# The head of a two-layer encoder kernel: order of loads, presets, first projection and first statistics

### What does this kernel compute?

```python
def _rmsnorm(x, g, eps=EPS):
    xf = x.astype(jnp.float32)
    y = xf * lax.rsqrt(jnp.mean(xf * xf, axis=-1, keepdims=True) + eps)
    return (y * g.astype(jnp.float32)).astype(x.dtype)
...
    h = x
    for l in range(DEPTH):
        lam_init = 0.8 - 0.6 * math.exp(-0.3 * l)
        u = _rmsnorm(h, g_mix[l])
        z = u @ w_in[l]

        c_q = _rmsnorm(z[..., OFF_CQ:OFF_CKV], g_q[l])
        c_kv = _rmsnorm(z[..., OFF_CKV:OFF_KR], g_kv[l])
        k_rope = _rope(z[..., OFF_KR:OFF_DQ], cos, sin)
...
        h = h + jnp.concatenate([o_mla, o_diff], axis=-1) @ w_out[l]

        u = _rmsnorm(h, g_mlp[l])
        h = h + jnp.square(jax.nn.relu(u @ w_up[l])) @ w_down[l]

    return _rmsnorm(h, g_final)
```

### What was edited?

SyncE issues the load of weight block 0 first, then the four of x, then block 1; the presets go to VectorE's queue. TensorE runs 16 transposes of the identity ahead of its first work. u is made straight from the turned x in PSUM, which now uses six banks: ScalarE makes the high parts, VectorE the low ones, and the copies to h follow behind. The high part of weight block 1 is made on GpSimd. TensorE takes the cq0 products of tiles 0 and 1 before it turns tiles 4 and 5, and those of tiles 2 and 3 before it turns 6 and 7; cq0's products with low u come last, cq1 after cq0, then ckv0, and the first statistics follow ckv0 where they preceded it. The splits of blocks 4 (kr) and 5 move ahead of the first statistics on ScalarE and VectorE. In the diff, the body of load (unchanged code that moved) and the reindented lines of TensorE's loop, now under `if l:`, are left out.

```diff
@@ -252,6 +252,7 @@
         bank = [ctx.enter_context(nc.psum_tensor(f"bank{b}", [P, SEQ], F32)) for b in range(8)]
         MISC_BANK, SC_BANKS, TR_BANKS, DV_BANKS = bank[5], bank[2:5], bank[6:8], [bank[2], bank[3], bank[6], bank[7]]
 
+        X_BANKS = [bank[b] for b in (4, 5, 6, 7, 2, 3, 4, 5)]
         Y_BANKS = ([bank[b] for b in (4, 6, 7, 0)], [bank[b] for b in (1, 2, 3, 5)])
         per_layer, counters = {}, []
 
@@ -300,6 +301,7 @@
         x_in = [once(f"x_in{j}") for j in range(KD // 2)]
         c_in, g_in, lam_in, consts_made = once("c_in"), once("g_in"), once("lam_in"), once("consts_made")
         xt_done, gt_done, gt_copied = once("xt_done"), once("gt_done"), once("gt_copied")
+        h_left, h_right = once("h_left"), once("h_right")
         lam_e, lam_m, lam_done = once("lam_e"), once("lam_m"), once("lam_done")
         gh_made, yt_done, y_left, y_right, y_out = (once(n) for n in ("gh_made", "yt_done", "y_left", "y_right", "y_out"))
 
@@ -404,49 +406,54 @@
 
         @block.sync
         def _(sp):
-            for sem in counters:
-
-                sp.sem_inc(sem, per_layer[id(sem)] - (2 if any(sem is f for f in bank_free[0:4]) else 0))
+            def load(l, b):
+
...
+                sp.dma_start(dst, src).then_inc(stage_full[s], 16)
+
+            load(0, 0)
             for j in range(KD // 2):
                 sp.dma_start(xin[:, :, j * 2 * P:(j + 1) * 2 * P],
                              x[0].rearrange("(t p) d -> p t d", p=P)[:, :, j * 2 * P:(j + 1) * 2 * P]).then_inc(x_in[j], 16)
+            load(0, 1)
             for l in layers(sp):
-                for b, (name, i) in enumerate(BLOCKS):
-                    if l == 0 and b == 2:
+                for b in range(STAGES if l == 0 else 0, NBLK):
+                    if l == 0 and b == RING:
                         sp.dma_start(consts[:, :], cst).then_inc(c_in, 16)
-                    s, last = STAGE[b], previous(b, STAGE)
+                    last = previous(b, STAGE)
 
                     sp.wait_ge(w_hi_made, val(w_hi_made, l, last + 1))
                     sp.wait_ge(w_lo_made, val(w_lo_made, l, last + 1))
...
-                    sp.dma_start(dst, src).then_inc(stage_full[s], 16)
+                    load(l, b)
             for tt in range(TT):
 
                 sp.wait_ge(y_left, tt + 1)
@@ -467,6 +474,11 @@
             for side, (a, b) in enumerate(((lam_q1, lam_q2), (lam_k1, lam_k2))):
                 pool.dma_start(lam_r[0:2, side, :], a).then_inc(lam_in, 16)
                 pool.dma_start(lam_r[2:4, side, :], b).then_inc(lam_in, 16)
+
+            pool.wait_ge(*staged(0, 1))
+            pool.wait_ge(*block_used(0, previous(1)))
+            pool.wait_ge(w_hi_made, val(w_hi_made, 0, 1))
+            nc.gpsimd.tensor_copy(w_hi[:, SLOT[1], :], stage[:, STAGE[1], :]).then_inc(w_hi_made, 1)
 
             def power(l, m, k, dst):
 
@@ -603,13 +615,6 @@
                 nc.scalar.activation(t[0], tmp_s[:, 0, :], ACT.Copy).then_inc(o_hi_made, 1)
 
 
-            for j in range(1, KD, 2):
-                act.wait_ge(xt_done, j + 1)
-                nc.scalar.activation(h[:, j, :], bank[j % 4][:, :], ACT.Copy).then_inc(bank_free[j % 4], 1)
-            for b in range(2):
-                split(0, b)
-            act.wait_ge(gt_copied, 1)
-
             def stream(l, j):
 
                 act.wait_ge(*stream_ready(l, j))
@@ -624,17 +629,50 @@
                                      ).then_inc(u_hi_made, 1)
                 square(l, j, h[:, j, :])
 
-            for j in range(KD):
-                stream(0, j)
+            def first_high(j):
+
+                act.wait_ge(xt_done, j + 1)
+                nc.scalar.activation(u_hi[:, j, :], X_BANKS[j][:, :], ACT.Copy, scale=cols(g_cols, G_MIX + j, 0, KD)
+                                     ).then_inc(u_hi_made, 1)
+
+            def first_copy(j):
+
+                act.wait_ge(u_lo_made, val(u_lo_made, 0, j + 1))
+                nc.scalar.activation(h[:, j, :], X_BANKS[j][:, :], ACT.Copy).then_inc(h_left, 1)
+
+            split(0, 0)
+            act.wait_ge(gt_copied, 1)
+            for j in range(4):
+                first_high(j)
+            first_copy(0)
+            first_copy(1)
+            for j in range(4, KD):
+                first_high(j)
+            act.wait_ge(h_left, 2)
+            square(0, 0, h[:, 0, :])
+            square(0, 1, h[:, 1, :])
+            first_copy(4)
+            act.wait_ge(w_hi_made, val(w_hi_made, 0, 2))
+            split(0, 2)
+            first_copy(2)
+            first_copy(3)
+            act.wait_ge(h_left, 5)
+            for n, j in enumerate((4, 2, 3)):
+                square(0, n + 2, h[:, j, :])
+            split(0, 3)
+            for j in range(5, KD):
+                act.wait_ge(h_right, j - 4)
+                square(0, j, h[:, j, :])
+            split(0, RING)
+            split(0, RING + 1)
             for l in layers(act):
                 if l == 0:
-                    for b in range(2, RING):
-                        split(0, b)
                     act.wait_ge(lam_e, 1)
                     nc.scalar.activation(lam_s[:, 1:2], lam_s[:, 0:1], ACT.Exp).then_inc(lam_e, 1)
 
                 for k, use in enumerate(LATENT_USES):
-                    split(l, k + RING)
+                    if l or k >= 2:
+                        split(l, k + RING)
                     if use == "kr":
                         act.wait_ge(proj_done, val(proj_done, l, USE[use] + 1))
                         nc.scalar.activation(krf[0:2 * ROPE, :], bank[BANK[use]][2 * ROPE:4 * ROPE, :], ACT.Copy
@@ -903,18 +941,6 @@
                                                ).then_inc(u_lo_made, 1)
 
 
-            for j in range(0, KD, 2):
-                dve.wait_ge(xt_done, j + 1)
-                nc.vector.tensor_copy(h[:, j, :], bank[j % 4][:, :]).then_inc(bank_free[j % 4], 1)
-                if j == 0:
-                    dve.wait_ge(gt_done, 1)
-                    nc.vector.tensor_copy(g_cols[:, :], bank[6][:, 0:G_ROWS]).then_inc(gt_copied, 1)
-            dve.wait_ge(lam_in, 64)
-            nc.vector.tensor_tensor_reduce(lam_r[:, 0, :], lam_r[:, 0, :], lam_r[:, 1, :], 1.0, 0.0, ALU.mult, ALU.add,
-                                           lam_s[:, 0:1]).then_inc(lam_e, 1)
-            for b in range(2):
-                split(0, b)
-
             def stream(l, j):
 
                 if l < DEPTH:
@@ -924,13 +950,43 @@
                                                    ).then_inc(u_lo_made, 1)
                 add_square(l, j, j == 0)
 
+            def first_low(j):
+
+                dve.wait_ge(u_hi_made, val(u_hi_made, 0, j + 1))
+                nc.vector.scalar_tensor_tensor(out=u_low(j), in0=X_BANKS[j][:, :], scalar=cols(g_cols, G_MIX + j, 0, KD),
+                                               in1=u_hi[:, j, :].bitcast(F32), op0=ALU.mult, op1=ALU.subtract
+                                               ).then_inc(u_lo_made, 1)
+
+            def first_copy(j):
+
+                nc.vector.tensor_copy(h[:, j, :], X_BANKS[j][:, :]).then_inc(h_right, 1)
+
+            for sem in counters:
+
+                dve.sem_inc(sem, per_layer[id(sem)])
+            dve.wait_ge(gt_done, 1)
+            nc.vector.tensor_copy(g_cols[:, :], bank[1][:, 0:G_ROWS]).then_inc(gt_copied, 1)
+            split(0, 0)
+            dve.wait_ge(gt_copied, 1)
             for j in range(KD):
-                stream(0, j)
+                first_low(j)
+            split(0, 1)
+            first_copy(5)
+            add_square(0, 0, True)
+            add_square(0, 1, False)
+            split(0, 2)
+            first_copy(6)
+            first_copy(7)
+            for n in range(2, KD):
+                add_square(0, n, False)
+            split(0, 3)
+            dve.wait_ge(lam_in, 64)
+            nc.vector.tensor_tensor_reduce(lam_r[:, 0, :], lam_r[:, 0, :], lam_r[:, 1, :], 1.0, 0.0, ALU.mult, ALU.add,
+                                           lam_s[:, 0:1]).then_inc(lam_e, 1)
+            split(0, RING)
+            split(0, RING + 1)
             for l in layers(dve):
                 chain[0] = 0
-                if l == 0:
-                    for b in range(2, RING):
-                        split(0, b)
 
                 stat_col(l, MISC_AT["mix_c"], D_MODEL, EPS)
                 stat_row(l, MISC_AT["mix_b"], rb[:, :])
@@ -1274,34 +1331,74 @@
 
 
             pe.wait_ge(consts_made, 4)
+            for i in range(16):
+                nc.tensor.transpose(bank[7][:, 0:P], ident[:, :], ident[:, :])
             pe.wait_ge(g_in, 96)
-            nc.tensor.transpose(bank[6][:, 0:G_ROWS], g_rows[0:G_ROWS, :], ident[0:G_ROWS, 0:G_ROWS]).then_inc(gt_done, 1)
-            for j in range(KD):
+            nc.tensor.transpose(bank[1][:, 0:G_ROWS], g_rows[0:G_ROWS, :], ident[0:G_ROWS, 0:G_ROWS]).then_inc(gt_done, 1)
+
+            def first_turn(j):
+
                 pe.wait_ge(x_in[j // 2], 16)
-                if j >= 4:
```

(111 more changed lines are left out.)

### What did one profiled run look like?

The page is one execution under the profiler, slowest core; times in us unless marked ns, Lnnn a source line. Parts: engine busy times, 40 slices in busy tenths (PEclk is TensorE's granted clock), DMA queues, the critical chain, the costliest instruction groups (busy, mean ns, idle before and its releaser), DMA issues.

```text
span 1279.9 us, 15395 instructions
## 1 busy us (share of the span) xinstructions
PE 1235.6 (97%) x5771; PEld 1006.2 (79%) x5771; DVE 792.5 (62%) x1259; ACT 515.5 (40%) x848; POOL 90.2 (7%) x125
## 2 busy tenths in 40 slices
PE   6999889999999999999999988999999999999997
PEld 4887568878888888888888766788888888888886
DVE  5558868866745555455656687688664554555454
ACT  5345756653322222222333466676432222222223
POOL 0001212210000000000000012222000000000000
PEclk9999999999999999999999999999999999999999
DMA  5431000121433333333324220002233333323321
GB/s 168 115 82 58 34 1 26 41 82 53 146 96 95 97 92 98 99 99 99 99 54 116 58 66 1 17 17 83 83 99 99 99 99 99 97 87 97 98 82 66
DMA packets 142300, 102.40 MB, mean 80 GB/s; under 512 B 5346, under 2 KB 138516, under 8 KB 142228
## 3 DMA queue, kind: packets, MB, share of 16 engines
q1 hardware_dynamic: 142000, 101.40, 26.7%
q10 hardware_dynamic: 100, 0.03, 0.0%
q0 software_dynamic: 128, 0.00, 0.0%
HBM read 99.32 MB, written 2.10 MB: 79 GB/s over the span
## 4 chain that ended last, share of the span: by engine, by line
PE 63%; issue 28%; DVE 4%; ACT 3%; DMA 1%; SPq 0%; POOL 0%; POOLq 0%; DVEq 0%; ACTq 0%
PE bank L1128 55%; PE bank L1196 3%; PE bank L1217 2%; PE bank L1168 1%; DVE pt_lo L829 1%; ACT pt_hi L550 1%; DMA stage<-in_w_in 1%; PE bank L1153 1%; PE bank L1311 1%; PE bank L1142 0%; ACT w_hi L520 0%; DVE e_t L809 0%; DVE tmp_s L1036 0%; DVE w_lo L767 0%; ACT e_x L531 0%
## 5 line engine op out<-in xcount | busy, mean ns | idle before, releaser
L520 ACT ACTIVATE w_hi<-stage 128x1024 fp32r<-128x1024 f32 (+2 forms) x198 | 196.9, 1001 | 494.1 <-PE bank L1128 445.3
L1128 PE MATMUL bank<-u_hi,w_hi 128*128 128x512 f32 x768 | 303.1, 395 | 7.2 <-DVE u_lo L922 5.5
L1128 PE MATMUL bank<-u_hi,w_lo 128*128 128x512 f32 x768 | 299.7, 390 | 0.0
L1128 PE MATMUL bank<-u_lo,w_hi 128*128 128x512 f32 x768 | 299.4, 390 | 0.0
L767 DVE TENSOR_TENSOR w_lo<-stage,w_hi 128x1024 fp32r<-128x1024 f32 (+2 forms) x192 | 225.0, 1177 | 60.3 <-ACT w_hi L520 60.2
L1128 PE MATMUL bank<-hid_hi,w_hi 128*128 128x512 f32 x512 | 199.2, 389 | 0.0
L1128 PE MATMUL bank<-hid_lo,w_hi 128*128 128x512 f32 x512 | 199.2, 389 | 0.0
L1128 PE MATMUL bank<-hid_hi,w_lo 128*128 128x512 f32 x512 | 199.2, 389 | 0.0
L1128 PEld LDWEIGHTS bank<-u_hi,w_hi 128*128 128x128 f32 x768 | 144.6, 188 | 39.7 <-issue 10.9
L1098 DVE TENSOR_TENSOR h<-h,bank 128x512 f32<-128x512 f32 x128 | 87.6, 686 | 136.1 <-PE bank L1128 136.1
L1128 PEld LDWEIGHTS bank<-u_hi,w_lo 128*128 128x128 f32 x768 | 144.4, 188 | 30.6
(11 more groups left out here) (172 smaller groups left out, 1458.7 us busy)
## 6 DMA issues: line engine op xcount, KB each, us to landing
stage<-in_w_up SPq DMA_DIRECT2D x64, 512.0 KB, 4.0
stage<-in_w_down SPq DMA_DIRECT2D x64, 512.0 KB, 3.5
stage<-in_w_in SPq DMA_DIRECT2D x32, 512.0 KB, 3.9
stage<-in_w_out SPq DMA_DIRECT2D x16, 512.0 KB, 3.5
xin<-in_x SPq DMA_DIRECT2D x4, 512.0 KB, 5.5
stage<-in_w_ukv SPq DMA_DIRECT2D x4, 512.0 KB, 3.3
out<-yout SPq DMA_DIRECT2D x4, 512.0 KB, 3.7
stage<-in_w_uq SPq DMA_DIRECT2D x4, 384.0 KB, 3.1
```

The costliest lines, as they stand in the source:

```text
L520: last = nc.scalar.activation(hi(w_hi, s)[:, :, d:d + n], st(r)[:, :, f:f + n], ACT.Copy)
L1128: mm = nc.tensor.matmul(acc, a, b, start=first and t == 0 and m == 0, stop=last and t == len(terms) - 1 and m == 2)
```

### How fast was the old version?

| what | value |
|---|---|
| time, median of 3 runs | 1281.99 us (1280.83 to 1282.56) |
| the profiled execution's own time | 1281.66 us |
| its span, from the first instruction to the last | 1279.9 us |
| mean granted TensorE clock | 0.994 |
| TensorE matmul busy | 1235.6 us (97% of the span) |
| VectorE busy | 792.5 us (62%) |
| ScalarE busy | 515.5 us (40%) |
| GpSimd busy | 90.2 us (7%) |
| bytes over the queue of the big loads | 101.40 MB, 26.7% of 16 DMA engines' span |

### What was predicted before the run?

TensorE, 97% busy, was taken as the bound. cq0's end at 17 to 19 us, 16.8 us of products, 1.5 us of statistics and a 1 to 2.5 us stand put kr 6.5 us earlier: 1275.5 us, range 1271 to 1279.5.

### Faster or slower?

New time over old: 0.9984, so close to no change.

| | before | after |
|---|---|---|
| time, median of 20 runs | 1283.12 us (1280.83 to 1286.92) | 1281.59 us (1277.2 to 1283.58) |
| ratio after / before | | 0.9984, 95% interval 0.9978 to 0.9991 |
| span of the profiled execution | 1279.9 us | 1278.1 us |
| first product of u and weights starts | 19.30 us | 12.05 us |
| cq0 done | 31.80 us (with cq1) | 19.85 us |

The kernel is 0.16% faster, about 2 us by the ratio; the medians differ by 1.5 us and the profiled spans by 1.8 us. The first product starts 7.25 us earlier, yet kr, the first work that both kernels do in the same way, starts only 2.06 us earlier. The rest went between those two points.

A forecast was written before the change was run, and what follows sets the result against it.

The forecast's parts named there:

- kr starting at about 38 us: Start of the kr products in the head: predicted at about 38 us against 44.56 us before, 6.5 us earlier.
- a gain at kr carries to the end: Everything behind kr's start: claimed that nothing there gives back the 6.5 us, as TensorE stays the limit.
- the term for the stand inside ckv1: TensorE's wait inside ckv1 for late first statistics, behind the splits of blocks 4 and 5: 1 to 2.5 us.
- With the loads ahead of the presets everything lands about 2.9 us earlier.: Loads at the kernel's start: x0 near 6 us, x3 near 11.5 us, weight block 1 near 13.2 us.
- TensorE then has useful products from about 9 us.: TensorE in the head, once loads land earlier: useful products from about 9 us, between the turns of x.
- The end of cq0 at 17 to 19 us.: End of the first product group, cq0, in the head: 17 to 19 us, after the last low u at 15 to 17.
- VectorE's low parts pace this stretch: Stretch up to cq0's end: VectorE's eight low parts of 0.74 us, then block 1's, pace TensorE; last low u 15 to 17 us.

### Why was the prediction wrong?

The forecast was 1275.5 us, 6.5 us less, from kr starting at about 38 us instead of 44.56 us. The direction was right. kr, the first product group that both kernels do in the same way, started at 42.50 us, and the kernel is 0.16% faster (1281.59 us against 1283.12 us). That a gain at kr carries to the end was right in the main: with kr at 37.77 us the kernel took 1276.27 us. About 1.1 us of the miss is in the base: the forecast started from 1281.99 us, the median of 3 runs, and over 20 runs the kernel before took 1283.12 us.

**The main cause** is the place of one instruction in VectorE's queue. The low part of weight block 5 stands ahead of the first statistics' 0.15 us step and waits for a load that lands at 33.38 us; the column sums were ready at 31.5 us. TensorE stands 2.41 us inside ckv1, and in the profiled execution the work behind the stand then takes 1.88 us longer, 1.6 us of it by a lower granted clock (0.66 from 37 to 42 us). With that one split moved behind the step, the kernel took 1276.27 us instead of 1281.59 us, TensorE had no wait there, and kr started 4.73 us earlier. In the prediction's terms it is the term for the stand inside ckv1 that was too small; a second step failed ahead of it.

- *"With the loads ahead of the presets everything lands about 2.9 us earlier."* Right for the large loads: block 1 was there at 12.96 us against a forecast of 13.2 us, the first x at 6.4 us against "near 6".
- *"TensorE then has useful products from about 9 us."* This step failed. The first product came at 12.05 us. The step took x to be what TensorE waits for, and left out the six small loads of gain rows, 25 KB in all, which ScalarE's queue issues meanwhile. The last of them was issued at 2.80 us before and had landed by 4.24 us; now it was issued at 3.13 us and landed 5.28 us later, at 8.41 us, among large loads that had started by then. TensorE turns the gain rows first, so it stood 3.1 us while x was there from 6.4 us on. With g_mix on a semaphore of its own and turned first, cq0 was done at 17.16 us instead of 19.85 us and the kernel took 1278.2 us. Speed has a part in it too, and the sum had no term for it: the 16 turns ahead of the first product took 3.60 us where 8 later ones took 0.87 us, so 1.9 us more than at the later rate. With g_mix first and the split of block 5 moved as well, TensorE ran slowly from about 8.7 us, and cq0 was done at 18.93 us, against 19.41 us with the split moved alone. How much the rows cost and how much the speed isn't settled. With the presets alone moved off SyncE, on the kernel before, the time did not change by more than noise (ratio 0.9997, 0.9988 to 1.0006), though the loads started 2.9 us earlier; the gain rows landed late there too, at 8.37 us. The Trainium skill, page "DMA: Bandwidth & Descriptors", section "Issuing engines are not separate DMA queues", says that DMAs started by ScalarE, SyncE and GpSimd run on the same 16 DMA engines and interleave. The landing time that grew from 1.4 to 5.3 us from the same issuing engine agrees with it.
- *"The end of cq0 at 17 to 19 us."* It was 19.85 us, 1.85 us behind the 18 us in the sum, a consequence of the step before. That VectorE's low parts pace this stretch was wrong too: they kept up (the last was done at 18.1 us, against a forecast of 15 to 17 us), and TensorE had no wait between 8.46 us and the end of ckv1's first half.
- *"TensorE may stand 1 to 2.5 us inside ckv1."* The mechanism was right: block 5 was loaded only behind the split of block 3, its split ended late, at 35.73 us (forecast 34 us), and the stand was 2.41 us. The term was mis-sized: 1.75 us were in the sum, and the price of what follows a stand was put at nothing. The granted clock was 0.66 from 37 to 42 us, and stat_b and 12 products took 5.52 us instead of 3.64 us: the stand and what followed it cost 4.3 us. With the stand filled by 20 useless transposes the clock stayed at 1.00 in the profiled execution, kr started at 41.07 us and the kernel took 1279.37 us.

So kr's missing 4.5 us (42.50 instead of 38) are 1.85 us ahead of cq0's end, 0.66 us of longer stand and 1.88 us of slower work behind it, which make 4.4 us. The range was too narrow as well: its upper end of 1279.5 us needed kr no later than about 42 us, and it had no room for a stretch at the lower clock.

### What carries over to other kernels?

When large loads are pulled forward, list every small load that the first consumer needs and ask whether it now lands in their crowd; give what is needed first its own semaphore. Before a wait for a load is moved ahead of a short step in an in-order queue, ask what else the step releases: 0.15 us of work behind a 4.15 us wait cost TensorE 2.4 us. Price a stand of TensorE at its length and give the range room for a slow stretch behind it: in one execution here 2.4 us of standing was followed by 1.9 us more, in another of the same length by 0.3 us.

### What did the runs show that was not expected?

- A stand of the same length need not cost the clock: behind 2.41 us of standing the windows showed 0.66 from 37 to 42 us in the changed kernel, behind 2.43 us 1.00 in the one with the gain rows first. The Trainium skill, page "TensorE: Matmul & The Clock Gate", section "What's actually happening", says that the clock gate goes by how busy the engine has been of late, and that its count does not start anew with the kernel; two equal stands with different outcomes agree with that. Nor does the head's clock by itself explain the spread of the times, 1277.2 to 1283.58 us over 20 runs of the changed kernel: the profiled execution, in which the clock fell, took 1279.91 us, the fourth shortest of them.
- The rest of the program varies too. From the start of kr to the end of the span the profiled executions of all seven kernels, which do the same work there, needed 1235.3 to 1237.6 us. With the gain rows first it was the longest, and the granted clock was 0.94 from 158 to 218 us, where the changed kernel's was 1.00 in the same stretch of work. So one profile gives the place of a loss in the head, and the medians its worth.
- In the first microseconds the windows' clock doesn't match the speed of the work. The changed kernel and the one with the split moved have the same program up to there; their windows, the changed kernel first (the granted clock is the third number from the end):

```profile
8.00:12.00 4.00, 3.54 (x17) 3.45 (x18) 2.59 (x4) 1.79 (x3) 0.00 (x0) 1.00 1.14 324
```

```profile
8.00:12.00 4.00, 3.48 (x18) 3.43 (x19) 2.90 (x5) 2.06 (x3) 0.00 (x0) 0.65 1.13 323
```

The one that shows 1.00 is the slower: its first 16 turns of x took 3.60 us against 3.20 us, and 8 later turns took 0.87 us in both. The 16 transposes of the identity ahead of the first work took 3.67 us (1.69 to 5.36) under a reading of 1.00, where 20 of them inside ckv1 took 2.19 us. By the durations TensorE began at about half speed in both, and those transposes did not change that here. Behind them it ran quickly only where the turns started by 6.7 us (8 in 1.10 us). Why the reading differs isn't shown, and what these transposes are worth was not tried.

- GpSimd's copy of a 128x1024 block took 1.04 us, against 1.06 us for the same high part on ScalarE.
